# The up-projection of a gated feed-forward block: four accumulator banks, weights rounded ahead of the convolution, gates one product later

**Profile.** The page is one execution under the profiler, slowest core; times in us unless marked ns, Lnnn a source line. Parts: engine busy times, 40 slices in busy tenths (PEclk is TensorE's granted clock), DMA queues, the critical chain, the costliest instruction groups (busy, mean ns, idle before and its releaser), DMA issues.

```text
span 2709.8 us, 37944 instructions
## 1 busy us (share of the span) xinstructions
PE 2424.4 (89%) x11870; PEld 1859.5 (69%) x11870; DVE 1670.2 (62%) x3180; ACT 1033.9 (38%) x1728; POOL 712.8 (26%) x542
## 2 busy tenths in 40 slices
PE   5999876999877888997998889999979989899996
PEld 3767544866646767887675668888857567688885
DVE  6868668868769667754547546563153583656512
ACT  3333453233453435544324334443233251444421
POOL 2201134211124334354110142223421003222233
PEclk9989988999988899998999999999999999999998
DMA  4523213432224323454221013323232101132321
GB/s 153 194 86 109 71 49 128 169 117 104 71 78 143 101 71 125 154 159 151 86 86 48 1 63 93 101 93 101 94 115 84 70 1 47 63 100 93 101 94 62
DMA packets 71529, 259.44 MB, mean 96 GB/s; under 512 B 7873, under 2 KB 9314, under 8 KB 69444
## 3 DMA queue, kind: packets, MB, share of 16 engines
q1 hardware_dynamic: 71364, 257.42, 28.4%
HBM read 255.29 MB, written 2.10 MB: 95 GB/s over the span
## 4 chain that ended last, share of the span: by engine, by line
PE 69%; DVE 13%; issue 9%; ACT 6%; POOL 1%; DMA 1%; DVEq 0%; ACTq 0%; SPq 0%; POOLq 0%
PE banks L969 6%; PE banks L971 6%; PE banks L965 6%; PE banks L994 4%; PE banks L988 4%; PE banks L987 4%; PE banks L703 3%; PE banks L704 3%; PE banks L708 3%; PE banks L480 2%; PE banks L863 2%; PE banks L481 2%; PE banks L485 2%; PE banks L882 2%; PE banks L893 2%
## 5 line engine op out<-in xcount | busy, mean ns | idle before, releaser
L1983 POOL TENSOR_TENSOR wl_t<-ring,wh_t 128x512 fp32r<-128x512 f32 x132 | 222.0, 1684 | 508.6 <-ACT wh_t L1240 508.6
L1441 DVE CUSTOM_DVE_ANT_0 banks<-m_t 128x512 f32<-128x512 f32 x384 | 314.2, 818 | 11.4 <-issue 0.7
L2025 POOL TENSOR_TENSOR wl_t<-ring,wh_t 128x512 fp32r<-128x512 f32 x132 | 170.9, 1295 | 488.2 <-ACT wh_t L1350 488.1
L1664 DVE TENSOR_TENSOR wl_t<-ring,wh_t 128x512 fp32r<-128x512 f32 x132 | 102.8, 781 | 226.6 <-ACT wh_t L1240 222.6
L1926 POOL TENSOR_TENSOR wl_t<-ring,wh_t 128x512 fp32r<-128x512 f32 x72 | 110.8, 1541 | 442.3 <-ACT wh_t L1058 442.2
L480 PE MATMUL banks<-xh_t,wh_t 128*128 128x512 f32 x512 | 209.1, 408 | 7.3 <-DVE y_t L1612 5.2
L969 PE MATMUL banks<-xh_t,wl_t 128*128 128x512 f32 (+1 forms) x960 | 204.2, 355 | 6.8 <-DVE wl_t L1868 6.8
L965 PE MATMUL banks<-xh_t,wh_t 128*128 128x512 f32 (+1 forms) x960 | 204.7, 355 | 5.7 <-DVEq L1865 5.6
L481 PE MATMUL banks<-xl_t,wh_t 128*128 128x512 f32 x512 | 202.9, 396 | 0.0
L971 PE MATMUL banks<-xl_t,wh_t 128*128 128x512 f32 (+1 forms) x960 | 202.9, 354 | 0.0
L1240 ACT ACTIVATE wh_t<-ring 128x1024 fp32r<-128x1024 f32 x132 | 138.9, 1054 | 162.7 <-PE banks L994 162.4
(11 more groups left out here) (344 smaller groups left out, 4940.6 us busy)
## 6 DMA issues: line engine op xcount, KB each, us to landing
ring<-w_d SPq DMA_DIRECT2D x338, 512.0 KB, 3.5
m_t<-wmod_d SPq DMA_DIRECT2D x96, 512.0 KB, 3.5
qh_t<-tables_d SPq DMA_DIRECT2D x6, 1024.0 KB, 4.7
m_t<-tables_d SPq DMA_DIRECT2D x6, 1024.0 KB, 6.9
par<-p_d SPq DMA_DIRECT2D x4, 696.0 KB, 4.7
x_t<-x_in_d SPq DMA_DIRECT2D x1, 2048.0 KB, 11.4
big<-tables_d SPq DMA_DIRECT2D x2, 1024.0 KB
out_d<-x_t SPq DMA_DIRECT2D x1, 2048.0 KB, 7.1
```

The lines of the kernel that those rows point to most:

```text
L1441: nc.vector.tensor_tensor_reduce(out=mod_scratch, in0=MRING[i % RM][:, half * 512:(half + 1) * 512], in1=cbc[:, w * D + half * 512:w * D + ...
L1983: pool.tensor_tensor(WL[j % 2][:, 0:512], slot2(j)[:, 0:512], WH[j % 2][:, 0:512].bitcast(F32), ALU.subtract).then_inc(sm2["w2_lo_a"], 1)
L2025: pool.tensor_tensor(WL[q % 2][:, 0:512], slot2(24 + q)[:, 0:512], WH[q % 2][:, 0:512].bitcast(F32), ALU.subtract).then_inc(sm2["w2_lo_a"], 1)
```

**Starting point.**

| what | value |
|---|---|
| time, median of 3 runs | 2721.55 us (2718.03 to 2723.92) |
| the profiled execution: its own time | 2711.67 us |
| the profiled execution: its span | 2709.8 us |
| mean granted TensorE clock | 0.959 |
| TensorE busy | 2424.4 us (89%) |
| VectorE busy | 1670.2 us (62%) |
| ScalarE busy | 1033.9 us (38%) |
| GpSimd busy | 712.8 us (26%) |

**Task.**

```python
def dwconv3(u, w, b):
    up = jnp.pad(u, ((0, 0), (1, 1), (0, 0)))
    return up[:, :-2] * w[0] + up[:, 1:-1] * w[1] + up[:, 2:] * w[2] + b

def conv_ffn(h, w_up, w_c, b_c, w_down):
    u = dwconv3(h @ w_up, w_c, b_c)
    gate, val = jnp.split(u, 2, axis=-1)
    return (jax.nn.silu(gate) * val) @ w_down

# in second_block, layer i
fx = rmsnorm_2(x, g_pre_ffn[i]) * (1.0 + sc2) + sh2
yx = conv_ffn(fx, w_up[i], w_ffn_conv[i], b_ffn_conv[i], w_down[i])
x = x + ga2 * rmsnorm_2(yx, g_post_ffn[i])
if not last:
    fc = rmsnorm_2(ctx, g_pre_ffn[i]) * (1.0 + csc2) + csh2
    yc = conv_ffn(fc, w_up[i], w_ffn_conv[i], b_ffn_conv[i], w_down[i])
    ctx = ctx + cga2 * rmsnorm_2(yc, g_post_ffn[i])
```

**Modification.** TensorE's products of the up-projection go through banks 0, 1, 4 and 5 in turn instead of 0 and 1, and a product waits for the release of the bank that was used four products ago. On ScalarE the rounding of the weights of product t+2 stands ahead of the middle tap of product t; sigmoid and high part of a gate stand one product later each than before (after the first and the second product of the following pair). On VectorE the low half of the weights stands ahead of the two outer taps, and the gate's products and low part are moved likewise. The loops of ScalarE and VectorE over the pass are written out; those of TensorE and GpSimd stay.

```diff
-                def product3(i, j):
-                    dst, hi, lo, xh, xl = acc(i), WH[j % 2], WL[j % 2], v["XH"], v["XL"]
+                def product3(i, j, bank=None):
+                    dst = acc(i) if bank is None else bank
+                    hi, lo, xh, xl = WH[j % 2], WL[j % 2], v["XH"], v["XL"]
...
+                banks = (0, 1, 4, 5)
                 for q in range(2, 4):
-                    product3(28 + q, 22 + q)
+                    product3(28 + q, 22 + q, ps[banks[q]][:, 0:n])
                 with pe.Fori(1, FK // 2) as g:
...
-                        later(f"acc2_{i % 2}_free", i // 2, 2)
+                        later(f"acc2_{i % 2}_free", i // 2 - 1, 2)
                         later("w2_hi", 22 + q + 1, 4)
-                        dst = ps[i % 2][:, 0:n]
+                        dst = ps[banks[q]][:, 0:n]
...
-                with act.Fori(0, FK // 2) as g:
-                    for q in range(4):
...
+                def gate_sigmoid(p):
+                    act.wait_ge(*at2("conv2", 6 + 2 * p + 2))
+                    nc.scalar.activation(v["SG"][p % 2], v["AG"][p % 2], ACT.Sigmoid).then_inc(sm2["gate_sig2"], 1)
+                def gate_high(p):
+                    act.wait_ge(*at2("gt2", p + 1))
+                    nc.scalar.activation(v["GH"][p], v["SG"][p % 2], ACT.Copy).then_inc(sm2["gh2"], 1)
+                for t in range(2 * FK):
+                    w_high(24 + t)
+                    p = t // 2
+                    dst, c = (v["AG"] if t % 2 == 0 else v["AV"])[p % 2], p + FK * (t % 2)
+                    act.wait_ge(*at2("acc2", 28 + t + 1))
+                    act.wait_ge(*at2("g_ready", p - 2 + FSTART))
+                    nc.scalar.activation(dst, ps[(0, 1, 4, 5)[t % 4]][:, 0:n], ACT.Identity, bias=p2c(P_FCB + c),
+                                         scale=p2c(P_FCW + 2 * FK + c)).then_inc(sm2["conv_mid"], 1)
+                    if t % 2 == 0 and p >= 1:
+                        gate_sigmoid(p - 1)
+                    if t % 2 == 1 and p >= 1:
+                        gate_high(p - 1)
+                gate_sigmoid(FK - 1)
+                gate_high(FK - 1)
...
-                with dve.Fori(0, FK // 2) as g:
...
+                def conv_up(t):
+                    p = t // 2
+                    dst, c, bank = (v["AG"] if t % 2 == 0 else v["AV"])[p % 2], p + FK * (t % 2), ps[(0, 1, 4, 5)[t % 4]]
+                    dve.wait_ge(*at2("conv_mid", 6 + t + 1))
+                    nc.vector.scalar_tensor_tensor(dst[:, 1:n], bank[:, 0:n - 1], p2c(P_FCW + c), dst[:, 1:n],
+                                                   ALU.mult, ALU.add).then_inc(conv_left[0 if is_ctx else 1], 1)
...
+                    dve.sem_inc(sm2[f"acc2_{t % 2}_free"], 1)
...
+                for t in range(2 * FK):
+                    w_low(24 + t)
+                    conv_up(t)
+                    if t % 2 == 0 and t >= 2:
+                        gate_products(t // 2 - 1)
+                    if t % 2 == 1 and t >= 3:
+                        gate_low(t // 2 - 1)
+                gate_products(FK - 1)
+                gate_low(FK - 1)
```

More of the change, by code:

```diff
@@ new lines, in conv_up @@
+                def conv_up(t):
[4 more added lines that the diff above has]
+                                                   ALU.mult, ALU.add).then_inc(conv_left[0 if is_ctx else 1], 1)
+                    dve.wait_ge(conv_left[0 if is_ctx else 1], t + 1 if is_ctx else l * 2 * FK + t + 1)
+                    nc.vector.scalar_tensor_tensor(dst[:, 0:n - 1], bank[:, 1:n], p2c(P_FCW + 4 * FK + c), dst[:, 0:n - 1],
+                                                   ALU.mult, ALU.add).then_inc(sm2["conv2"], 1)
+                    dve.wait_ge(*at2("conv2", 6 + t + 1))
+                    dve.sem_inc(sm2[f"acc2_{t % 2}_free"], 1)
@@ new lines, in gate_products, with gate_low @@
+                def gate_products(p):
+                    sg = v["SG"][p % 2]
+                    dve.wait_ge(*at2("gate_sig2", p + 1))
+                    nc.vector.tensor_tensor(sg, sg, v["AG"][p % 2], ALU.mult).then_inc(sm2["gate_mul2"], 1)
+                    dve.wait_ge(*at2("gate_mul2", p + 1))
+                    nc.vector.tensor_tensor(sg, sg, v["AV"][p % 2], ALU.mult).then_inc(sm2["gt2"], 1)
+                def gate_low(p):
+                    dve.wait_ge(*at2("gh2", p + 1))
+                    nc.vector.tensor_tensor(v["GL"][p], v["SG"][p % 2], v["GH"][p].bitcast(F32), ALU.subtract).then_inc(sm2["g_ready"], 1)
```

**Effect.** The kernel now needs 0.99% less time.

The changed kernel takes 2693.75 us (2688.22 to 2697.45, four runs) against 2719.79 us for the kernel before (four runs): a ratio of 0.9901 with a 95% interval of 0.9876 to 0.9927, or 26.0 us (19.9 to 33.7 by the interval). The profiled executions took 2711.67 us before and 2688.22 us after, both under the median of their kernel, and their spans differ by 23.5 us (2709.8 and 2686.3), so that much of the gain can be placed in the traces.

What follows compares the result with a forecast made beforehand. TensorE bounds the wide passes; in the context pass VectorE nearly sets the pace once waits go. 17.6 us from pairs plus about 1 us per start, less friction, gives about 19 off 2721.55: 2703 us, between 2695 and 2714.

Steps and rivals of the forecast that it cites:

- The wide passes are worth nothing in their loops: Two 512-column up-projection passes: TensorE is the bound without a gap, 5.44 us per product, so earlier ScalarE or VectorE gains nothing.
- The context pass has 2.16 us of waits in four products: 256-column up-projection pass: four products take 13.68 us against 11.52 of TensorE groups; the change opens the circle of waits.
- A pair of products was put at 6.0 us: Context pass: a pair falls from 6.84 to 6.0 us, with VectorE at some 5.8 next to TensorE's 5.76.
- VectorE's work, sized at 4.71 us: Context pass, per pair: four taps 1.92, two low halves 1.56 at 0.78 each, three gate steps 1.23 us.
- The gaps, sized at 1.1 us: Context pass, VectorE: about 1.1 us per pair between dependent steps, added to its own work.
- The term: Context pass: 0.84 us saved per pair over 21 pairs, 17.6 us.
- About 1 us at each of the three starts: Starts of the three up-projection passes: the third product no longer waits behind the first's taps; about 1 us each, less friction.
- The way to a slower kernel: Every low half meets GpSimd at 1.38 us, VectorE paces pairs at 7.2 us, kernel near 2729 us; slower had chance 0.06.

**Why the prediction missed by a little.**

The direction, the place and the kind of wait that was removed held; the time, 2693.75 us, came out 9 us under the forecast of 2703 and just below its lower end of 2695. Of the 9 us, 1.8 are the base: the kernel before stands at 2719.79 us with its fourth run, and the forecast was counted from 2721.55. The other 7 us are the gain, 26.0 instead of 19.

- **The wide passes are worth nothing in their loops: held.** A product takes 5.44 us before and after, as TensorE has no gap there, and the forty products from the fifth on take 217.6 us in both wide passes of the kernel before, of the changed one and of every variant that was run.
- **The context pass has 2.16 us of waits in four products: held, and all of it was won.** Four products went from 13.68 to 11.52 us, which is TensorE's own twelve groups of 0.96 us. The whole pass went from 151.1 to 128.2 us, and those 22.9 us are nearly all of the outcome: the profiled span fell by 23.5 us.
- **A pair of products was put at 6.0 us because VectorE, with 5.8 us of work and gaps, would nearly set the pace: the step that failed.** The pair takes 5.76 us. VectorE idles 0.94 of them (0.70 and 0.24 us ahead of the two low halves), so it needs 4.82, and TensorE alone sets the pace. VectorE's work, sized at 4.71 us, is 4.58: a low half takes 0.69 us, not 0.78, which was a mean over halves of 0.68 to 1.68 us with a median of 0.69. The gaps, sized at 1.1 us, are 0.24: with the loops written out, the second tap follows the first after 0.03 us, where 0.15 us passed before. The last 0.2 us, from 5.8 to 6.0, had no row behind them. The term at its measured size, 1.08 us instead of 0.84 over 21 pairs, is 22.7 instead of 17.6 us; with the starts as forecast the time would have been about 2697 us.
- **About 1 us at each of the three starts, less some friction from code that runs for the first time: held in two of three.** The third product of the context pass waited 1.30 us for a bank's release before and 0.26 us, for its weights, after; the fifth waited 0.62 us before and not at all after, and the first four products took 1.8 us less. The first wide pass became 1.5 us shorter. The second became 0.9 us longer, as its first two products ran at half the clock for part of their time (last section). No run shows the friction as a cost of its own.
- **The way to a slower kernel, every low half in GpSimd's way and 7.2 us for a pair: it did not come about, and the runs show why.** With the taps put back ahead of rounding and low half, and all the rest of the change kept, a pair took 7.38 us and the kernel 2730.75 us, 10.0 us above the kernel before. There one of VectorE's two halves in a pair starts 0.16 us into GpSimd's and takes 1.68 us, and the gate's second product starts 0.30 us into GpSimd's next half and takes 1.40 us instead of 0.42. In the changed kernel VectorE and GpSimd wait for the same rounding, VectorE's half starts 0.05 us ahead, and takes 0.69.

The main cause of the 26 us is therefore that the order of work lets TensorE run without a gap over the 256-column pass, four products in 11.52 us instead of 13.68 and the pass in 128.2 us instead of 151.1, and this took several parts at once. Leaving the banks at two, with the rest of the change, kept 13.5 us of gain, with 12.22 us for four products: the last tap frees the bank just too late, which costs 0.34 us in each pair. Leaving each gate in its own pair kept 12.65 us, with 12.54 us for four products: ScalarE's wait in the gate delays a rounding, and GpSimd's half of the weights comes late. Leaving the taps first lost all of it and 10.0 us more, with 14.76 us for four products. None did it alone: with nothing but the loops written out the kernel won 9.8 us (four products in 13.20 us; the trace of the context pass shows 4.4 us of it), with the late gates added to that it was 14.3 us slower than before, and with the rounding ahead added instead 4.5 us slower. That the gate in ScalarE's queue was the larger part, the theory the runs began with, is refuted as it stood: without the rounding ahead, a later gate only moves its second product into GpSimd's way (1.44 us instead of 0.42).

Which of VectorE and GpSimd starts first is what the order settles. Of their two subtractions the one that started first took its own time (0.69 us on VectorE, 1.29 on GpSimd) and the other was stretched (to 1.80 on GpSimd, to 1.68 on VectorE). A tap, which reads one operand from PSUM, took 0.48 us beside a running GpSimd half. The Trainium skill, in "SBUF — State Buffer", section "Who interferes with whom", says that a VectorE instruction with two SBUF inputs contends with a GpSimd instruction that reads SBUF, and that issue order decides who blocks; the traces of the subtractions agree. The same section of the Trainium skill says that a VectorE instruction with at most one SBUF input, outside its 2-port modes, does not contend; the traces of the taps agree.

**What to carry to other kernels.**

Where several engines pass a tile round, write down for each engine the order of its own queue and what each item waits for: moving one item (here the gate alone, or the rounding alone) may lose time, while two moves and one more buffer together close all gaps. When VectorE and GpSimd share a job, let both start on the same event, ahead of VectorE's other work, so that the engine with time to spare pays for the contention. And when sizing an engine against the pace of another, take the gaps between its instructions from a stretch that is written as the new one will be, not from a loop, and look at the spread of a mean before it becomes a term.

**What the runs showed of the hardware that was not expected.**

In the second wide pass of after, the pair of first products took longer than in the kernel before (2325.5 to 2332.4). The view of that line in this stretch (ns, shortest, median, longest; first and last start):

```profile
L721 PE MATMUL banks<-xh_t,wh_t x16: 387/396/792, 2301.1 to 2310.8; 128*128 128x512 f32 x16
```

The same sixteen matmuls are spread over 9.7 instead of 6.9 us. The granted clock from 2301.1 to 2311.1 us was 0.70, so part of them ran at 1.2 GHz; TensorE had been busy for 6.23 of the 11 us ahead (7.21 of 11 before, where the clock in the pair was 1.00). What made one of the two fall is not shown.

Such a start costs about 2.4 us. In the changed kernel the first four products took 22.3 us in the first wide pass, with a clock of 1.00 over its first 10 us, and 24.7 us in the second, with 0.70. With each gate left in its own pair it was the other way round: 24.7 us in the first, with 0.70, and 22.2 us in the second, with 1.00. With the rounding ahead alone the clock fell to 0.70 in both starts, and they took 26.6 and 26.7 us, where the kernel before took 23.8 at 1.00. So a context pass can be shorter by 1.5 us and the whole kernel longer, as it was there.
